# Turning attention probabilities: scaled exponentials and true transposes instead of matmuls with a scaled identity

## What was changed

Before, VectorE made a 128x512 tile `product`, the identity with its columns multiplied by gate / sum for each of four heads, and TensorE turned and scaled the exponentials at once by a matmul with it. Now VectorE multiplies the exponentials themselves, in place (512 elements a partition for one key tile, 1024 for two), and TensorE turns them with `pe.transpose` and the plain identity. The tile `product` is gone, and with it VectorE's wait for the previous unit's turn. Of the keys, those that go to partitions 0 to 63 are turned by `pe.transpose`; the copies for partitions 64 to 127 stay matmuls with the identity.

```diff
-        product = sb("product", [P, BANK])[:, :]
...
                 for b, off in enumerate((N_KS, N_KW, N_KC, N_VC)):
                     for g in range(NG):
                         for t in range(TT):
-                            for half in range(2 if b < 2 else 1):
-                                last = pe.matmul(ps[half * DH:(half + 1) * DH, 4 + b, (g * TT + t) * P:(g * TT + t + 1) * P],
-                                                 z[:, t, off + g * DH:off + (g + 1) * DH], ident, start=True, stop=True)
+                            at_t, keys = (g * TT + t) * P, z[:, t, off + g * DH:off + (g + 1) * DH]
+                            last = pe.transpose(ps[0:DH, 4 + b, at_t:at_t + P], keys, ident)
+                            if b < 2:
+                                pe.matmul(ps[DH:P, 4 + b, at_t:at_t + P], keys, ident, start=True, stop=True)
                 last.then_inc(nk_turned, 1)
...
                     for kc in range(t + 1):
                         for h in range(HPG):
-                            last = pe.matmul(ps[:, 4 + kc, h * P:(h + 1) * P], e[:, h, kc * P:(kc + 1) * P],
-                                             product[:, h * P:(h + 1) * P], start=True, stop=True)
+                            last = pe.transpose(ps[:, 4 + kc, h * P:(h + 1) * P], e[:, h, kc * P:(kc + 1) * P], ident)
                     last.then_inc(at_turned, 1)
...
                     tt(by_parity, by_parity, gate3[:, t, g * HPG:(g + 1) * HPG, br + 1].rearrange("p (j a) -> p a j", a=2),
                        ALU.mult)
-                    if u >= 1:
-                        dve.wait_ge(at_turned, u)
-                    tt(product.rearrange("p (h q) -> p h q", h=HPG), ident.unsqueeze(1).to_broadcast([P, HPG, P]),
-                       w.unsqueeze(2).to_broadcast([P, HPG, P]), ALU.mult, at_scaled)
+                    keys = (t + 1) * P
+                    e = E[:, u % 2, 0:HPG * keys].rearrange("p (h k) -> p h k", h=HPG)
+                    tt(e, e, w.unsqueeze(2).to_broadcast([P, HPG, keys]), ALU.mult, at_scaled)
```

## The computation

```python
o_cmp = einsum("bghtn,bngd->btghd", p, v_cmp)          # compressed branch
# selected and window branch, for 8 heads in 2 groups, head width 64
sc = einsum("bqghd,bgqsd->bghqs", q, k)
pr = softmax(where(ok, sc, NEG), axis=-1)
o_slc = einsum("bghqs,bgqsd->bqghd", pr, v)            # o_win alike, with its own k and v
o = gates[..., 0] * o_cmp + gates[..., 1] * o_slc + gates[..., 2] * o_win
y_nsa = o @ w_o
```

## Baseline

| what | value |
|---|---|
| time before, median of 3 runs | 1868.7 us (1868.48 to 1872.06) |
| the profiled execution's own time | 1872.28 us |
| its span | 1870.5 us |
| TensorE matmul busy | 1820.9 us (97%) |
| TensorE weight load busy (overlaps) | 988.7 us (53%) |
| VectorE busy | 628.2 us (34%) |
| ScalarE busy | 374.0 us (20%) |
| mean granted TensorE clock | 0.994 |
| chain that ended last | PE 91%, DMA 4%, DVE 2% |

### Its profile

How to read it: one execution, slowest core, us unless ns; L and a number is a source line. 1 busy time by engine, 2 the same in 40 slices (tenths; PEclk the granted TensorE clock), 3 DMA queues, 4 the chain that set the end, 5 groups by cost and what they waited for, 6 DMA issues and landing times.

```text
span 1870.5 us, 27880 instructions
## 1 busy us (share of the span) xinstructions
PE 1820.9 (97%) x11248; PEld 988.7 (53%) x11249; DVE 628.2 (34%) x1515; ACT 374.0 (20%) x611; POOL 0.3 (0%) x5
## 2 busy tenths in 40 slices
PE   8999999999999999999899999999999999999997
PEld 6555878754444444444375558786544444444432
DVE  4944412164322222222267443022543222222223
ACT  2024411021111111111120244110211111111111
POOL 0000000000000000000000000000000000000000
PEclk9999999999999999999989999999999999999999
DMA  8433343536999999999844332535569999999994
GB/s 294 153 135 103 123 180 135 225 155 253 388 408 395 405 399 413 403 398 400 323 175 172 102 131 91 182 134 224 203 260 395 404 403 402 410 400 405 397 405 192
DMA packets 118760, 522.42 MB, mean 279 GB/s; under 512 B 9252, under 2 KB 27812, under 8 KB 68584
## 3 DMA queue, kind: packets, MB, share of 16 engines
q1 hardware_dynamic: 118632, 520.61, 71.2%
HBM read 519.53 MB, written 1.05 MB: 278 GB/s over the span
## 4 chain that ended last, share of the span: by engine, by line
PE 91%; DMA 4%; DVE 2%; SPq 1%; issue 1%; ACT 1%; DVEq 0%; ACTq 0%
PE ps L1050 22%; PE ps L632 18%; PE ps L640 16%; PE ps L1059 12%; PE ps L1095 6%; PE ps L1030 6%; DMA arena<-in_moe_w_dram 3%; DMA arena<-in_w_in_dram 2%; PE ps L777 1%; PE ps L1013 1%; PE ps L1017 1%; PE ps L980 1%; PE ps L934 1%; PE ps L765 1%; PE ps L1076 1%
## 5 line engine op out<-in xcount | busy, mean ns | idle before, releaser
L1050 PE MATMUL ps<-arena,wide 128*32 128x512 f32 x4096 | 451.3, 592 | 0.0
L1050 PEld LDWEIGHTS ps<-arena,wide 128*32 128x32 f32 x4096 | 133.5, 110 | 304.6 <-issue 304.6
L632 PE MATMUL ps<-wide,arena 128*128 128x256 f32 x1152 | 260.0, 386 | 8.3 <-DMA arena<-in_w_in_dram 6.9
L1059 PE MATMUL ps<-arena,PT 128*32 128x512 f32 x2048 | 245.8, 598 | 1.3 <-DMA arena<-in_moe_w_dram 1.3
L632 PEld LDWEIGHTS ps<-wide,arena 128*128 128x128 f32 x1152 | 221.5, 194 | 40.9 <-DMA arena<-in_w_in_dram 5.2
L1875 DVE SCALAR_TENSOR_TENSOR y_slots<-ps,slot_gate,y_slots 128x512 fp32r<-128x512 f32 x126 | 94.6, 750 | 273.3 <-ACT y_slots L1384 273.3
L1095 PE MATMUL ps<-y_slots,pickT 128*128 128x512 f32 x504 | 149.6, 418 | 9.3 <-DVE y_slots L1875 9.3
L1384 ACT ACTIVATE y_slots<-ps,slot_gate 128x512 fp32r<-128x512 f32 x126 | 86.7, 688 | 347.5 <-PE ps L1059 347.5
L640 PE MATMUL ps<-arena,wide 128*128 128x512 f32 (+1 forms) x384 | 155.6, 561 | 0.0
L1865 DVE TENSOR_TENSOR PT<-ps,PT 128x256 f32<-128x256 f32 x64 | 27.2, 424 | 350.7 <-ACT PT L1379 350.7
L1095 PEld LDWEIGHTS ps<-y_slots,pickT 128*128 128x128 f32 x504 | 85.7, 190 | 75.4 <-issue 52.0
(11 more groups left out here) (272 smaller groups left out, 1299.6 us busy)
## 6 DMA issues: line engine op xcount, KB each, us to landing
arena<-in_moe_w_dram SPq DMA_DIRECT2D x384, 1024.0 KB, 11.0
arena<-in_w_in_dram SPq DMA_DIRECT2D x16, 2048.0 KB, 8.2
third<-in_w_in_dram SPq DMA_DIRECT2D x12, 2048.0 KB, 8.2
arena<-in_w_in_dram SPq DMA_DIRECT2D x8, 1024.0 KB, 9.1
arena<-in_ret_w_o_dram SPq DMA_DIRECT2D x4, 2048.0 KB, 11.6
arena<-in_shared_w_dram SPq DMA_DIRECT2D x6, 1024.0 KB, 10.5
arena<-in_conv_w_pw_dram SPq DMA_DIRECT2D x2, 2048.0 KB, 7.7
third<-in_nsa_w_k_dram SPq DMA_DIRECT2D x2, 2048.0 KB, 8.5
```

What stands on the lines that cost most here:

```text
L632: last = pe.matmul(out[:, i * T:(i + 1) * T], w[:, k, c * P:(c + 1) * P], act[:, k, :], start=(k == 0), stop=(k == kc - 1))
L1050: last = pe.matmul(ps[i * SEAT:(i + 1) * SEAT, 6, :], xg[:, p // BATCH % 2, k, s:s + SEAT], w13[:, k, :, :], start=(k == 0), stop=(k == KD ...
L1059: last = pe.matmul(ps[rows, bank, :], hT[:, p % 2, j, rows], w_down[v % E_SLOTS][:, j, h * BANK:(h + 1) * BANK], start=(j == 0), stop=(j = ...
```

## Measured

The edit hardly moved the run time (-0.32%).

The changed kernel takes 1863.8 us (median of 10 runs, 1861.6 to 1866.8) against 1870.1 us before in the same comparison (10 runs, 1867.9 to 1872.1): a ratio of 0.9968 with a 95% interval of 0.9959 to 0.9978, so 6.3 us faster (4.1 to 7.7 us). The forecast was 1855 us, in a range of 1851 to 1861 us. It started from an earlier median of 1868.7 us for the kernel before, 1.4 us under the one here.

The account below looks back on a forecast made before the run. The prediction took TensorE to bound the kernel, with VectorE's added time hidden in slack. From 1868.7 us it subtracted 12.2 us for the attention's turns and 1.6 us for the keys, giving about 1855 us, range 1851 to 1861 us.

Parts of the forecast that it names:

- That the saving on TensorE carries to the end: Whole kernel: TensorE holds 91% of the chain that ended last, so its saving should shorten the span by its full size.
- The attention's turns, 12.2 us: Attention units: each matmul replaced by a transpose saves about 0.127 us; 48 turns a layer save 6.1 us, two layers 12.2.
- The keys without an upper half, 0.8 us a layer: Keys' turning: eight lone matmuls a layer become transposes, saving an estimated 0.8 us a layer, 1.6 us in all.
- The keys with both halves, nothing: Keys' turning: eight matmuls a layer become lower-half transposes beside upper-half matmuls that stay; estimated saving nothing.
- VectorE's longer multiply stays hidden: Attention, two key tiles: multiply takes 1.22 us for 0.69 us, adding 0.53 us in four units a layer, hidden by 2.4 us.
- The weight loads that follow the attention move along with it: Loads after the mixer: released by its progress, they should move with it; no separate size given.
- The strongest case against a saving: Sixteen attention units: lower clock or switch costs and waits for the multiply lose some 1 us each, about 1873 us; slower 0.03.

## Looking back

### Why the prediction was wrong: the cost of a changed array width, and a slack read at the wrong consumer

**The main cause.** The change made the kernel 6.3 us faster (ratio 0.9968, 0.9959 to 0.9978) where 13.7 us was forecast. The turns of the attention (exponentials turned by transposes instead of matmuls) gave 11.6 us. About 4.0 us of that was paid back where the keys are turned, though 1.6 us more had been expected there, and 2.1 us in a new wait of TensorE for copied probabilities. The keys' payment is the larger error: 5.62 us a layer instead of 3.64 us before, for fewer records, because transposes and 64 column wide matmuls were put in alternation.

**That the saving on TensorE carries to the end: right.** The chain that ended last is TensorE's, 93%, and the three terms read from TensorE's timeline add up to -5.5 us, inside the measured interval of 4.1 to 7.7 us won. Read whole, the stretch of each layer from ahead of the keys to the next wait for weights became 2.9 us shorter.

**The attention's turns, 12.2 us: right.** Each two-tile turn went from 1.89 to 0.93 us, each one-tile turn from 0.99 to 0.49 us: 5.8 us a layer, 11.6 us in all. The price of a transpose came from sixteen of the same shape, 0.109 us each; in groups of eight it came to 0.116 us, which is most of the 0.6 us by which this term was too large.

**The keys without an upper half, 0.8 us a layer: right.** Eight of the 24 matmuls that turn a layer's keys have no partner in the other half of the partitions. As transposes these eight cost 0.91 us; as matmuls they are an estimated 1.74 us, two records each at 0.109 us.

**The keys with both halves, nothing: wrong, and the term that failed.** The other sixteen matmuls are eight pairs, one to the lower and one to the upper partitions. The prediction put nothing for making the lower one a transpose: it took such a mixed pair to cost what the pair of matmuls cost. Before, the whole block of 48 records lasted 3.64 us; without the 1.74 us of the lone eight, that is 0.24 us for each of the eight pairs, so the records of the two halves ran side by side (four records one after the other would be 0.44 us). The old trace shows it. These are two stretches of 0.2 us of the kernel before, the first among the pairs and the second among the lone ones, with PE's busy time on this block's line, the records under way, the granted clock, the DMA share and GB/s:

```profile
115.50:115.70 0.20, 0.20 (x10) 1.00 0.00 0
...
117.50:117.70 0.20, 0.20 (x4) 1.00 0.00 0
```

The prediction used only the block's total. After the change a pair takes 0.59 us. Of that 0.33 us is a transpose and two matmul records in series, since the halves no longer overlap, and 0.26 us is lost at its two changes. Eight pairs lose 2.8 us a layer; less the 0.8 us of the lone ones, 2.0 us.

What the changes cost, and between what, four kernels show. With all transposes first and all matmuls behind them, the same operations took 3.73 us instead of 5.62 us, and the kernel 1859.8 us instead of 1863.8 us. With transposes and matmuls alternating on the lower partitions alone a pair still took 0.59 us, so the loss needs no change of the output's half. With both 128 columns wide an alternating pair took 0.33 us: no loss. With matmuls only, 128 and 64 columns wide in turn, a pair took 0.78 us instead of 0.44 us: loss without any transpose. The loss is 0.13 to 0.17 us for each change between full-width work and a matmul 64 columns wide, and a transpose with 64 columns of weights behaves as full-width work: eight of them went over to a 128 wide line without a loss (0.91 us, where eight 128 wide transposes took 0.93 us).

The Trainium skill, page "TensorEngine Tiling (Array Packing)", section "Tiling Modes", says that "changing tiling mode (not just tile) drains the TensorE", and its section "Restrictions and Gotchas" that column tiling excludes the transpose mode for float32 inputs. I infer from the two that a float32 transpose of 64 columns runs on the whole array and a matmul of 64 columns on half of it, so that each neighbourhood of the two is a change of mode. This case agrees: no loss between full-width transposes and matmuls (0.33 us a pair), a loss between widths (0.59 and 0.78 us a pair). That the lost time is a drain, and not an exposed weight load, no trace here separates.

**VectorE's longer multiply stays hidden: wrong.** VectorE now multiplies the exponentials themselves, 0.54 us longer for two key tiles. The prediction compared the multiply of unit 2 (the third of the eight attention units of a layer) with the turn of the same unit and found 2.4 us of slack. That slack was there, but another consumer had less. The kernel before, timeline; VectorE's scaling of the retention, its masking of unit 3, ScalarE's copy of unit 2's probabilities, and TensorE's use of them:

```profile
182.81 3.56 DVE L1643 TENSOR_SCALAR arena<-arena,mv,rstd 128x256 f32<-128x256 f32 x8
...
186.41 1.22 DVE L1439 TENSOR_TENSOR E<-ps,consts 128x1024 f32<-128x1024 f32 x1
...
192.79 1.02 ACT L1199 ACTIVATE PT<-ps 128x1024 f32<-128x1024 f32 x1
...
194.77 1.08 PE L790 MATMUL ps<-PT,arena 128*64 128x256 f32 x8
```

The same after, with the longer multiply first:

```profile
182.44 1.23 DVE L1438 TENSOR_TENSOR E<-E,coef 128x1024 f32<-128x1024 f32 x1
...
183.70 3.56 DVE L1641 TENSOR_SCALAR arena<-arena,mv,rstd 128x256 f32<-128x256 f32 x8
...
187.29 1.23 DVE L1438 TENSOR_TENSOR E<-ps,consts 128x1024 f32<-128x1024 f32 x1
...
193.68 1.02 ACT L1198 ACTIVATE PT<-ps 128x1024 f32<-128x1024 f32 x1
...
194.76 1.08 PE L789 MATMUL ps<-PT,arena 128*64 128x256 f32 x8 [1.03 <-ACT PT L1198]
```

VectorE's queue goes from the multiply of unit 2 through 3.56 us of scaling to the masking of unit 3; ScalarE makes the exponentials of unit 3 before it copies unit 2. Before, the copy ended at 193.81 us and TensorE came for it at 194.77 us: 0.96 us of slack. After, the multiply is 0.54 us longer, and TensorE, with two shorter turns since the scores of unit 2 (0.50 and 0.95 us), comes 1.45 us sooner: 1.99 - 0.96 = 1.03 us, the wait that is seen. Most of it is TensorE's own saving, that ran into a chain of other engines which had not become shorter. With the scaling passes moved behind unit 3 the wait at unit 2 was gone, waits of this kind fell from 2.1 to 0.6 us in all, and the kernel took 1860.6 us. The 0.6 us are a new wait at unit 3, 0.30 us a layer, behind the moved passes.

**The weight loads that follow the attention move along with it: it held on the whole.** TensorE waited 6.9 us for the layers' weights before and 5.9 us after, and hardly more than a microsecond for those of the experts in either.

**The strongest case against a saving** in the prediction named a cost at each change between transpose and matmul and a wait for the longer multiply, and priced both in the sixteen attention units, at some 1 us a unit together. Both things exist, but at other places: the cost of changes between the keys, not around the 128 wide turns, and the wait once a layer. They took 6 us of the 11.6 us that the turns gave, not all.

**What stays open.** With the keys turned as before and the attention's change kept, the kernel took 1863.0 us where 1860 us was expected, although its block of the keys was back at 3.64 us. The interval of its ratio, 0.9944 to 0.9970, holds both 1860 us and the changed kernel's time. In the profiled execution two stretches behind the waits for weights ran at a granted clock of 0.92 and 0.94, and 32 records took 8.86 us instead of 7.17 us in each, 3.4 us together. Why the runs of this kernel had a slightly lower mean clock, and whether that made their times, was not settled.

### What to carry to other kernels

Before you replace matmuls by transposes, read how the old ones share the array: here the block of keys averaged 76 ns a record where a transpose took 109 ns, because the halves of its pairs ran side by side, and the float32 transposes took that away. Keep operations of the same width together, since each change between full width and 64 columns costs about 0.15 us here. And when TensorE gets faster in a loop with other engines, look for the slack at each of its next waits, through the queues of the other engines, and subtract TensorE's own saving from it.

### What the runs showed of the hardware

- A float32 transpose of a tile of 128 partitions is one record and costs 0.109 us in a group of sixteen and 0.114 to 0.116 us in groups of eight, with 64 columns as with 128. That is half of a float32 matmul of that size (two records, 0.24 us in groups of eight).
- Matmuls of 64 columns to the lower and to the upper partitions ran side by side: a pair took 0.24 us, where the records one after the other would take 0.44 us.
- Transposes and matmuls that are both 128 wide alternate without loss (0.33 us a pair).
- Between 128 and 64 column wide matmuls, or between a transpose and a 64 column wide matmul, each change loses 0.13 to 0.17 us.
- After a wait of TensorE for a load the granted clock fell for a few microseconds in some cases and not in others. In the kernel before, after 2.21 us without a matmul, it was 0.50 (the 1.2 GHz level) from 254 to 257 us and 1.00 (the 2.4 GHz level) from 258 us on, and 32 records took 8.79 us. After waits of 1.99 and 2.27 us in the kernel with the keys turned as before they took 8.86 us. After waits of 2.41 us in the changed kernel and 2.50 us in the one before they took 7.17 us. One fall costs 1.6 to 1.7 us, a quarter of the effect measured here.
